# Key stage of a hybrid decoder layer: query turns moved late, pooled input in 144-column products placed around the last key turns, long GpSimd operations cut into quarters

**Profile.** The page is one execution under the profiler, slowest core; times in us unless marked ns, Lnnn a source line. Parts: engine busy times, 40 slices in busy tenths (PEclk is TensorE's granted clock), DMA queues, the critical chain, the costliest instruction groups (busy, mean ns, idle before and its releaser), DMA issues.

```text
span 262.0 us, 3604 instructions; the slowest of 8 cores (256.7 to 262.0 us)
## 1 busy us (share of the span) xinstructions
PE 244.7 (93%) x1373; PEld 212.2 (81%) x1373; DVE 179.6 (69%) x247; ACT 163.6 (62%) x209; POOL 68.0 (26%) x65
## 2 busy tenths in 40 slices
PE   7499999999479999899999998999999999999995
PEld 7499999877368987789999886778888888888983
DVE  1568994958876665663344117899896987969872
ACT  2567798755837433656656329796956929849350
POOL 1000070254893564103364265900000000000000
PEclk9769999999759999869999999999999999999999
DMA  6999999262010001999342638999999999998002
GB/s 109 317 320 335 309 346 313 94 240 88 0 40 0 4 0 20 296 291 369 150 160 88 259 139 273 288 298 319 330 338 340 338 331 343 331 324 315 4 0 80
DMA packets 9600, 55.93 MB, mean 213 GB/s; under 512 B 1344, under 2 KB 1600, under 8 KB 4080
## 3 DMA queue, kind: packets, MB, share of 16 engines
q1 hardware_dynamic: 9552, 55.67, 63.9%
q0 software_dynamic: 32, 0.03, 0.1%
HBM read 55.18 MB, written 0.52 MB: 213 GB/s over the span
## 4 chain that ended last, share of the span: by engine, by line
PE 81%; DVE 4%; POOL 3%; DMA 3%; POOLq 3%; ACT 3%; issue 1%; SPq 0%; ACTq 0%
PE ps L1284 20%; PE ps L1286 20%; PE ps L1285 20%; PE ps L1553 6%; PE ps L1533 4%; DMA x_raw<-in_x 3%; POOLq L176 3%; PE ps L1425 2%; PE ps L1460 2%; PE ps L1515 1%; PE ps L1512 1%; ACT w_hi L690 1%; DVE fin L1107 1%; PE ps L1516 1%; DVE kT_lo L1130 1%
## 5 line engine op out<-in xcount | busy, mean ns | idle before, releaser
L973 DVE TENSOR_TENSOR w_lo<-w_raw,w_hi 128x2048 fp32r<-128x2048 f32 x31 | 69.4, 2286 | 6.9 <-ACT w_hi L690 6.9
L690 ACT ACTIVATE w_hi<-w_raw 128x2048 fp32r<-128x2048 f32 (+2 forms) x43 | 72.0, 1721 | 0.0
L648 POOL TENSOR_TENSOR w_lo<-w_raw,w_hi 128x2048 fp32r<-128x2048 f32 (+1 forms) x8 | 33.5, 4195 | 36.1 <-ACT w_hi L690 36.1
L1284 PE MATMUL ps<-w_hi,gT_hi 128*128 128x512 f32 (+1 forms) x96 | 36.6, 381 | 0.3 <-POOL w_lo L648 0.3
L1286 PE MATMUL ps<-w_hi,gT_lo 128*128 128x512 f32 (+1 forms) x96 | 36.0, 375 | 0.0
L1285 PE MATMUL ps<-w_lo,gT_hi 128*128 128x512 f32 (+1 forms) x96 | 36.0, 375 | 0.0
L1284 PEld LDWEIGHTS ps<-w_hi,gT_hi 128*128 128x128 f32 x96 | 18.0, 188 | 4.2 <-POOL w_lo L648 0.7
L1286 PEld LDWEIGHTS ps<-w_hi,gT_lo 128*128 128x128 f32 x96 | 18.0, 188 | 3.5
L1285 PEld LDWEIGHTS ps<-w_lo,gT_hi 128*128 128x128 f32 x96 | 18.1, 188 | 3.3
L1553 PE MATMUL ps<-v,probT 128*128 128x96 f32 x144 | 20.4, 275 | 0.0
L1553 PEld LDWEIGHTS ps<-v,probT 128*128 128x128 f32 x144 | 19.2, 190 | 1.1
(11 more groups left out here) (205 smaller groups left out, 548.8 us busy)
## 6 DMA issues: line engine op xcount, KB each, us to landing
w_raw<-in_w SPq DMA_DIRECT2D x39, 1024.0 KB, 9.4
x_rows<-in_x_rows SPq DMA_DIRECT2D x7, 512.0 KB, 7.6
w_raw<-in_w SPq DMA_DIRECT2D x3, 768.0 KB, 17.1
x_raw<-in_x SPq DMA_DIRECT2D x2, 1024.0 KB, 14.8
w_kv_raw<-in_w_kv SPq DMA_DIRECT2D x2, 576.0 KB, 8.4
x_raw<-in_x SPq DMA_DIRECT2D x1, 1104.0 KB, 22.4
w_kvb_raw<-in_w_kvb SPq DMA_DIRECT2D x1, 1024.0 KB, 25.0
x_raw<-in_x SPq DMA_DIRECT2D x1, 576.0 KB, 8.2
```

Source lines behind the costliest of these rows:

```text
L648: pool.tensor_tensor(w_lo[s][:, 0:w], w_raw[s][:, 0:w], w_hi[hi_slot(n)][:, 0:w].bitcast(F32), ALU.subtract).then_inc(w_lo_on_pool, 1)
L690: last = a.activation(w_hi[hi_slot(n)][:, c], w_raw[s][:, c], ACT.Copy, scale=gain)
L973: last = d.tensor_tensor(w_lo[s][:, 0:w], w_raw[s][:, 0:w], w_h[:, 0:w].bitcast(F32), ALU.subtract)
L1284: pe.matmul(out, l_h, r_h, start=first, stop=False)
```

**Starting point.**

| what | value |
| --- | --- |
| time, median of 3 runs | 274.26 us (262.98 to 277.69) |
| the profiled execution: span of its slowest core (core 1) | 262.0 us |
| spans of the 8 cores in it | 256.7 to 262.0 us |
| granted clock of the two dies in it | 0.967 and 0.967 |
| PE / PEld busy | 244.7 us (93%) / 212.2 us |
| DVE / ACT / POOL busy | 179.6 / 163.6 / 68.0 us |
| share of the chain that ended last | PE 81%, DVE 4%, POOL 3%, DMA 3%, ACT 3% |

**Computes.**

```python
h = concat([meta_tokens, x])                       # 16 + 1024 rows of 1024
z = rms_norm(h, attn_norm_g) @ w_in                # 512 pool | 384 c_q | 256 c_kv | 32 k_rope
u_pool, c_q, c_kv, k_rope = split(z)
# pooling mixer: windows 2, 4, 8, 16 for four groups of 128 columns
p[g] = causal_mean(u_pool[g], window[g]) - u_pool[g]
y_pool = concat(p[g] @ w_pool[g]) * pool_scale
# latent attention, 8 heads, 64 plain + 32 rotary columns per head
q = (rms_norm(c_q) @ w_q_b);  kv = rms_norm(c_kv) @ w_kv_b
q_nope, q_rope, k_nope, k_rope = (rms_norm of each)
q_rope, k_rope = apply_rope(q_rope), apply_rope(k_rope)
y_mla = causal_softmax(q @ k.T / sqrt(96)) @ v
h = h + concat([y_pool, y_mla]) @ w_out
g = rms_norm(h, ffn_norm_g)
h = h + (silu(g @ w_gate) * (g @ w_up)) @ w_down   # width 2816
return h[16:]
```

**Modification.** The query turns move from steps 3 and 4 to steps 6 and 7, and the pooled input from steps 5 to 8 to places after `key_turn(5)`, after `key_turn(6)` and between `key_turn(7)` and `key_turn(8)`. The pooled input is made in three 144-column products for each weight block, in place of one of 288 columns (high weights with high and low input side by side) and one of 144; VectorE reads 144 columns once, in place of a sum of two halves and a product, and writes to two buffers in turn. The last key turn now stands ahead of all scores. The root of the queries' sums is taken by ScalarE from the sums with the constant as its bias, and its two operands are made earlier by VectorE. GpSimd's gain product and its low parts run in quarters, key rotary parts stand between them, and ScalarE's high parts of the pooled weights run in halves, VectorE's low parts of one of them in quarters. The product of probabilities and values of the last tile takes 128 rows in place of 20, and GpSimd writes ones in the valid rows only.

```diff
@@ -582,7 +583,8 @@
             pool.wait_ge(z_done, NT + 1)
             pool.memset(v_flat[:, NT * HEADS * (VDIM + 1):], 0.0).then_inc(v_padded, 1)
             pool.wait_ge(v_padded, 1)
-            pool.memset(v[:, :, :, VDIM:VDIM + 1], 1.0).then_inc(v_padded, 1)
+            pool.memset(v[:, 0:NT, :, VDIM:VDIM + 1], 1.0).then_inc(v_padded, 1)
+            pool.memset(v[0:META + FILL, NT, :, VDIM:VDIM + 1], 1.0).then_inc(v_padded, 1)
             pool.wait_ge(x_sq_done, 1 + len(X_ROWS) - len(SQ_ON_DVE))
             pool.dma_start(kT_hi[HD:HD + 1, :, :], io["key_mask"]).then_inc(mask_landed, 16)
...
@@ -613,24 +615,32 @@
             s = raw_slot(GAINED_ON_POOL)
             pool.wait_ge(cols_landed, 16)
             pool.wait_ge(raw_landed[s], raw_count(GAINED_ON_POOL))
-            w = w_raw[s][:, :].rearrange("p (k c) -> p k c", k=KT // 2)
-            pool.tensor_tensor(w, w, cols[:, C_ATTN + KT // 2:C_ATTN + KT, None].to_broadcast([P, KT // 2, POOLW]),
-                               ALU.mult).then_inc(w_gained, 1)
+            for k in range(KT // 2):
+                w = w_raw[s][:, POOLW * k:POOLW * (k + 1)]
+                c = C_ATTN + KT // 2 + k
+                pool.tensor_tensor(w, w, cols[:, c:c + 1].to_broadcast([P, POOLW]), ALU.mult).then_inc(w_gained, 1)
+            key_rope(2)
             pool.wait_ge(fac_ready, 2)
             pool.tensor_tensor(qs[:, :, 0:NOPE], qraw[:, :, 0:NOPE],
                                fac[:, QN0:QN0 + HEADS, None].to_broadcast([P, HEADS, NOPE]), ALU.mult)
             link(pool.tensor_tensor(qraw[:, :, NOPE:HD], qraw[:, :, NOPE:HD],
                                     fac[:, QR0:QR0 + HEADS, None].to_broadcast([P, HEADS, ROPE]), ALU.mult))
+            key_rope(3)
             link(rotate(qraw[:, :, NOPE:HD], q_cos[:, None, :].to_broadcast([P, HEADS, ROPE]),
                         q_sin[:, None, :].to_broadcast([P, HEADS, ROPE]), qra, qrb, HEADS))
             pool.tensor_tensor(qs[:, :, NOPE:HD], qra[:, :, :], qrb[:, :, :], ALU.add).then_inc(qs_ready, 1)
+            key_rope(4)
             def windows(step):
                 g = GROUP_ORDER[step]
                 pool.wait_ge(u_ready, step + 1)
-                src = u
+                if step >= 1:
+                    pool.wait_ge(p_ready, step)
+                own = (u, u2)[step % 2]
+                src = own
                 for level in range(g + 1):
                     shift = 2 ** level
                     start = 2 * shift - 1
...
@@ -639,23 +649,29 @@
                                             ALU.add))
                     src = dst
                 link(pool.tensor_scalar(src[:, META:], src[:, META:], 1.0 / 2 ** (g + 1), None, ALU.mult))
-                pool.tensor_tensor(p_raw[:, g, :], src[:, META:], u[:, META:], ALU.subtract).then_inc(p_ready, 1)
-            def split_lo(n):
-                s, w = raw_slot(n), SIZES[n]
+                pool.tensor_tensor(p_raw[:, g, :], src[:, META:], own[:, META:], ALU.subtract).then_inc(p_ready, 1)
+            def split_lo(n, pieces=range(4)):
+                s, w = raw_slot(n), SIZES[n] // 4
                 pool.wait_ge(w_hi_ready, n + 1)
-                pool.tensor_tensor(w_lo[s][:, 0:w], w_raw[s][:, 0:w], w_hi[hi_slot(n)][:, 0:w].bitcast(F32),
-                                   ALU.subtract).then_inc(w_lo_on_pool, 1)
-            for t in range(2, NT + 1):
-                key_rope(t)
-                if t == 3:
-                    split_lo(T_POOL + 1)
-                if t >= 5:
-                    windows(t - 5)
-                if t == 6:
-                    split_lo(T_MIX)
+                for i in pieces:
+                    c = slice(w * i, w * (i + 1))
+                    last = pool.tensor_tensor(w_lo[s][:, c], w_raw[s][:, c], w_hi[hi_slot(n)][:, c].bitcast(F32),
+                                              ALU.subtract)
+                if pieces[-1] == 3:
+                    last.then_inc(w_lo_on_pool, 1)
+            split_lo(T_POOL + 1, (0, 1))
+            key_rope(5)
+            split_lo(T_POOL + 1, (2, 3))
+            key_rope(6)
+            key_rope(7)
+            split_lo(T_MIX)
+            windows(0)
+            key_rope(8)
+            for step in range(1, POOL_GROUPS):
+                windows(step)
             for n in ON_POOL[2:]:
                 split_lo(n)
             pool.wait_ge(mask_landed, 16)
...
@@ -668,7 +684,7 @@
                 s = raw_slot(n)
                 a.wait_ge(raw_landed[s], raw_count(n))
                 if n == GAINED_ON_POOL:
-                    a.wait_ge(w_gained, 1)
+                    a.wait_ge(w_gained, KT // 2 if half else KT // 4)
                 before = last_in(hi_slot, n)
                 if before is not None:
...
@@ -834,28 +851,30 @@
                 a.activation(qT_hi[0:HD, h, :], ps[0:HD, 7, :].rearrange("p (h c) -> p h c", h=4), ACT.Copy,
                              scale=q_scale[0:HD, :]).then_inc(qT_hi_ready, 1)
-            for i in range(NT + 3):
-                if i <= NT:
-                    key_squares(i)
-                    values(i)
-                    key_root(i)
+            for i in range(NT + 1):
+                if i == 7:
+                    qT_high(1)
+                key_squares(i)
+                values(i)
+                key_root(i)
+                if i == 6:
+                    qT_high(0)
                 if i >= 2:
                     kT_high(i - 2)
                 if i == 1:
-                    split_hi(T_POOL)
-                    a.wait_ge(fin_ready, 2)
-                    a.activation(fac[:, QN0:N_FAC], fin[:, QN0:N_FAC], ACT.Sqrt).then_inc(root_ready, 1)
-                if i == 2:
-                    split_hi(T_POOL + 1)
-                if i == 3:
-                    qT_high(0)
-                if i == 4:
-                    qT_high(1)
+                    a.wait_ge(q_sum_ready, 1)
+                    a.activation(fac[:, QN0:QN0 + HEADS], ss_qh[:, 0:HEADS], ACT.Sqrt, bias=eps_bq[:, :],
+                                 scale=1.0 / NOPE)
+                    a.activation(fac[:, QR0:QR0 + HEADS], ss_qh[:, HEADS:2 * HEADS], ACT.Sqrt, bias=eps_bq[:, :],
+                                 scale=1.0 / ROPE).then_inc(root_ready, 1)
+                if i in (2, 3):
+                    split_hi(T_POOL, i - 2)
+                if i in (4, 5):
+                    split_hi(T_POOL + 1, i - 4)
                 if i == 6:
                     split_hi(T_MIX)
-                if i == 9:
-                    a.wait_ge(p_ready, POOL_GROUPS)
-                    a.activation(p_hi[:, :, :], p_raw[:, :, :], ACT.Copy).then_inc(p_hi_ready, 1)
+            kT_high(NT - 1)
+            kT_high(NT)
             a.activation(r2[:, :], ss[:, 0:1], ACT.Exp, scale=0.0)
...
@@ -885,6 +904,8 @@
                              ps[:, half, 0:2 * P].rearrange("p (k c) -> p k c", k=2), ACT.Copy)\
                     .then_inc(ya_hi_ready, 1)
+            a.wait_ge(p_ready, POOL_GROUPS)
+            a.activation(p_hi[:, :, :], p_raw[:, :, :], ACT.Copy).then_inc(p_hi_ready, 1)
             exponentials(0)
             for h in range(HEADS):
                 take_probT(h, 0)
...
@@ -959,19 +980,20 @@
                 return d.scalar_tensor_tensor(out=out, in0=raw, scalar=cols[:, c:c + 1], in1=hi.bitcast(F32),
                                               op0=ALU.mult, op1=ALU.subtract)
-            def split_lo(n):
+            def split_lo(n, block=None):
                 s, w_h = raw_slot(n), w_hi[hi_slot(n)]
+                blocks, first = GAINS.get(n, (1, None))
                 d.wait_ge(w_hi_ready, n + 1)
                 if n in GAINS:
-                    blocks, first = GAINS[n]
                     w = SIZES[n] // blocks
-                    for k in range(blocks):
+                    for k in range(blocks) if block is None else (block,):
                         c = slice(w * k, w * (k + 1))
                         last = low_gained(w_lo[s][:, c], w_raw[s][:, c], w_h[:, c], first + k)
                 else:
                     w = SIZES[n]
                     last = d.tensor_tensor(w_lo[s][:, 0:w], w_raw[s][:, 0:w], w_h[:, 0:w].bitcast(F32), ALU.subtract)
-                last.then_inc(w_lo_ready, 1)
+                if block is None or block == blocks - 1:
+                    last.then_inc(w_lo_ready, 1)
             def low(part, count, ready, done):
...
@@ -1091,6 +1113,9 @@
             d.tensor_scalar(eps_b[:, :], fin[:, B0:B0 + NT + 1], EPS, None, ALU.mult)
             d.scalar_tensor_tensor(out=fin[:, R0:R0 + NT + 1], in0=ss[:, R0:R0 + NT + 1], scalar=1.0 / ROPE,
                                    in1=eps_a[:, :], op0=ALU.mult, op1=ALU.add).then_inc(fin_ready, 1)
+            link(d.scalar_tensor_tensor(out=b_q[:, :], in0=ss_q[:, :], scalar=1.0 / Q_RANK, in1=eps_a[:, 0:1],
+                                        op0=ALU.mult, op1=ALU.add))
+            link(d.tensor_scalar(eps_bq[:, :], b_q[:, :], EPS, None, ALU.mult))
```

(106 more changed lines are left out.)

**Predicted.** TensorE was taken to bound the stage, though not by its own work alone; 11.7 us at most removed and 6 us added gave about 5.7 us less than 262 to 263 us: 257.5 us predicted, range 252 to 269 us.

**After the run.** Slower: a run takes 3.5% more time than it did.

The changed kernel takes 273.07 us (median of 5 runs, 272.5 to 282.79). The kernel before takes 262.98 and 263.51 us in the two runs that are compared with it, and the ratio is 1.035 (95% interval 1.033 to 1.038): 9 us slower, where about 6 us faster was forecast.

What follows compares the result with a forecast made beforehand.

Steps and rivals of the forecast that it cites:

- the early hole: TensorE's path, 66.0 to 79.2 us: about 5.2 us idle and about 3 us of work stretched by low clock removable.
- a VectorE operation on 8 columns: Keys' stage: took 3.64 us beside GpSimd's gain product, delaying ScalarE's root and key copies; second key turn waited 3.77 us.
- the sum of what the change adds: Short products 2.9 us, ScalarE's halves 1.5 us, second query turn about 1 us, bank 7 reads about 0.6 us: 6 us.
- ScalarE's high parts in halves: Steps 2 to 5, beside the key copies: put at 1.5 us added.
- the second query turn: Follows the first by one key turn only: waits about 1 us for its copies.
- reads of PSUM bank 7 between pooled inputs: Between pooled inputs in the keys' stage: cost about 0.6 us.
- the short products: Pooled input: 0.11 us for each of three 144-column products, 32 triples costing 2.9 us more than pairs.
- The end of the keys' stage: Removes 1 us of 1.6 us idle between 103.0 and 109.6 us, perhaps 2.5 us of low clock to 117.0 us.
- the strongest way to a miss: New waits keep the clock low elsewhere, and short products cost 0.12 us each or more: about 264 us, no faster.

**Why the prediction was wrong.**

The change was to take out a hole in TensorE's work early in the keys' stage, move query turns and pooled input behind it, and cut GpSimd's long operations. It was forecast at 257.5 us and measured 273.07 us, 3.5% (3.3 to 3.8%) slower than before.

**The main cause.** The moved work waits for things that the new order makes late. TensorE gets three new waits of 3.3, 3.2 and 3.0 us on the slowest core, each with a stretch of low clock behind it. With those three mended (the low-part quarters of one weight tile a step earlier, query turns two steps apart, GpSimd's late low parts in whole operations again) the kernel took 267.6 us where the unedited change took 280.7 us on the same chip and the kernel before 272.4 us. That is 0.981 against 1.029 of the kernel before. The largest single piece is the last quarter of that low part: it stood on VectorE behind the copy of a key turn, and the first pooled-input product waited 3.3 us for it. With the quarters a step earlier and nothing else changed, the ratio fell to 1.006 and the stage from the norm row to the first turn of probabilities from 58.2 to 51.6 us. Next is GpSimd at the start of the feed-forward: whole operations alone gave 1.018, and took the time from the feed-forward's input to the end from 110.9 to 106.6 us. Last is the query turn: two steps apart alone gave 1.024, inside the interval of 1.029 (1.022 to 1.035), since the wait for the weights then grew to 4.0 us; the first of the two stages fell by 1.2 us. These single edits ran on another chip than the unedited change they are compared with.

**The gain in the early hole was forecast rightly in size.** I said that the hole from 66 to 74 us and the low clock after it would go, 5.2 us of idle time and about 3 us of low clock. TensorE was busy for 17.49 of 17.49 us at full clock between 60.07 and 77.56 us. On the slowest cores the products of the seventh tile ended at 77.6 us in place of 89.0 us, by the medians of the eight cores at 76.4 in place of 87.1 us. About 3.7 us of that is work moved behind them (two query turns of 1.09 and 0.60 us and a pooled input of 2.0 us). So 7 to 8 us was won there. The cause that I gave for the hole, a VectorE operation on 8 columns of 3.64 us, is only one way into it. On two of the eight cores of the kernel before that operation took 0.23 us, and TensorE still stood idle 5.5 us, for the queries that GpSimd rotates after its long gain product:

```profile
PE ps L1444 <- POOL qs L627: 5.5, 1, 5.5
```

That wait goes because the query turns stand later. What shorter gain products and the changed root are worth beside it was not measured.

**The step that failed: the sum of what the change adds.** I put the new waits at 1.5 us for ScalarE's high parts in halves, 1 us for the second query turn and 0.6 us for reads of PSUM bank 7 between pooled inputs, and counted 6 us in all with the short products.
- The wait for the pooled weights' last quarter was not in the sum at all. I followed what bank and buffer the moved products need, and not where VectorE makes their last operand: in step 7, behind the key's low part, in the very step whose end needs it. It measured 3.3 us, and TensorE ran at 0.58 of its full clock for the 8.1 us that followed.
- The wait of the second query turn was put at 1 us and measured 2.5 to 3.0 us. Between the two turns stands one key turn of 1.0 us, while ScalarE and VectorE first finish the same step's sums and root, and a VectorE quarter that took 1.67 us beside GpSimd.
- The late low parts of GpSimd were not priced. I read the cut into quarters as a gain for VectorE and did not ask what it does to GpSimd. At the feed-forward's start eight quarters took 12.37 us, where two whole operations took 9.48 us before, and TensorE waited 3.2 us for 0.3 before. Of the 2.9 us between them 2.0 us is one quarter that took 3.31 us in place of 1.29 us beside a 2048-column low part of VectorE. The Trainium skill, page "SBUF — State Buffer", section "Who interferes with whom", says that a VectorE instruction with two SBUF inputs contends with a GpSimd instruction that reads SBUF, over a shared port pair that is an exclusive lock. The trace agrees: beside whole GpSimd operations VectorE's sum of two columns took 4.39 us and ended with them, beside quarters 0.26 us.
- ScalarE's halves, at 1.5 us, cost nothing that shows: TensorE had no wait in the steps where they stand. The reads of bank 7, at 0.6 us, measured 0.5 us.

**A term mis-sized.** The short products were put at 0.11 us each, 2.9 us in all. The direct cost was just that (2.9 us up to the first score), but with pairs of 288 and 144 columns restored the kernel took 274.5 us in place of 280.7: twice as much. Of the other part 2.3 us lies between the first score and the first turn of probabilities, where the clock was 1.00 in place of 0.50; what kept it up stays open.

**The end of the keys' stage.** I expected 1 us of the 1.6 us of idle time there to go, and 2.5 us back from the low clock after 109.6 us. About 1.3 us of idle time is left (0.8 us for the last key copy, 0.5 us for a pooled input), and the clock did not come back: 0.50 from 112.9 to 119.1 us in the changed kernel, and on one core from 104 to 116 us even with the three waits gone. In the changed order with pairs of 288 columns it was 1.00 on all eight cores, but the kernel before has such pairs too, and 0.50. This term of the gain failed, and its cause stays open.

**A gain that I had at nothing.** The product of probabilities and values of the last tile takes 128 rows in place of 20, and I gave it no term. For each head the group of six products that ends with that tile took 0.64 us in place of 0.90 us, 2.1 us for eight heads, and the stage from the first turn of probabilities to the feed-forward's input took 47.4 us in place of 49.6. No run isolated it, but the stage was 46.5 to 47.2 us in all the edited kernels. So the sum was further off than 9 us against 6 us says.

As the strongest way to a miss I had named new waits (at the query turn and ahead of the scores) that keep the clock low in another stretch. New waits with low clock are what happened, but the two larger of the three stood elsewhere, and I priced that way at 264 us, with waits of 1 us rather than 3.

**What to carry to other kernels.**

When work is moved later in a stage, list for each moved product every operand and the place in its producer's queue where the last piece is made; a piece of 0.9 us queued behind a copy that belongs to the same step cost about 6 us here, with the low clock behind the wait. Cutting an engine's long operation helps the neighbour it shares a port with and slows the engine itself, so cut only where the neighbour's work is the urgent one: ahead of the feed-forward it was not. Whether the quarters of the keys' stage pay was not tested. A wait on TensorE is to be priced with the low clock behind it, and two waits in a row hide each other: mending the first alone gave about 1.2 us. A cause read on one core is worth looking up on the others: the same hole had another last wait on two of eight.

**What the runs showed of the hardware that was not expected.**

- Eight quarters of a GpSimd operation took 12.37 us where two whole ones took 9.48 us in the same place, and VectorE's three 2048-column low parts beside them 8.22 us in place of 6.68 us. VectorE began them earlier and ended no earlier; GpSimd ended 2.9 us later.
- At full clock the same 432 columns took 0.33 us as three products of 144 columns and 0.245 us as a pair of 288 and 144. That is 0.11 and 0.12 us for a product: the time went by the number of products more than by their columns. The Trainium skill, page "TensorE: Matmul & The Clock Gate", section "Back-to-back issue gap", says that in a stream of weight loads and products the spacing is set by both; the numbers here agree with that.
- Under the scores and pooled mixers the clock was 0.50 for 6 to 12 us while TensorE was busy without a break (12.00 of 12.00 us from 104 to 116 us on one core with the three edits). A full TensorE did not by itself keep the clock high. One execution of the same kernel had both: in the second profile of the three edits six cores fell to 0.50 there and two stayed at 1.00.
- Six products of which the last tile's take 20 rows needed 0.90 us to the next operation, against 0.64 us with 128 rows throughout. Fewer rows made the group longer; why, no run here shows.
- On the two other chips the feed-forward ran at 0.81 for stretches of 30 us with TensorE busy throughout (195 to 225 us on one core of the changed kernel); on the first chip that kernel had 0.98 from 175 to 255 us.
